# A hybrid encoder layer on eight cores: squares and head gates to VectorE, bias layout and a layer-norm step to ScalarE, output quarters in sequence

## The chip, the cores and the metric

One Trainium2 chip, all 8 of its cores, every core with the same program on its own 128 of the 1024 tokens (and 64 tokens of history in front of them). The cores exchange nothing. The metric is the device time of one execution in microseconds, that of the slowest core; lower is better.

## What is computed

One layer of width 2048, cut to what matters here:

```python
h = rmsnorm(x, norm_g)
ua, va, ga, q, k, v, gb, xc, gc = split(h @ w_in)          # 5120 columns
va = layernorm(gelu(va)) * ln_g + ln_b
ya = gelu(ua) * (per head group: (w_s * mask) @ va + b_s)   # blocks of 128 positions
logits = q @ k.T / 8 + rel_bias[bucket(key - query)]        # window of two 64-chunks
yb = softmax_with_sink(logits) @ v                          # 16 heads, 4 kv heads
yc = (trailing means of xc over 2/4/8/16 tokens - xc) @ w_pool * scale
mix = concat(ya * silu(ga), yb * silu(gb), yc * silu(gc))
out = rmsnorm(x + mix @ w_out, final_g)
```

## The kernel before

The work is a list of 56 **steps**. Each is one block of weights, 512 rows by 512 columns of float32, 1 MB: 40 steps for the ten column groups of `w_in` (kv 0 to 3, xc 4 to 7, q0 8 to 11, q1, va, ua, gb0, gb1, ga, gc) and 16 for the four column quarters o0 to o3 of `w_out`. Every step n goes through the same line: SyncE issues its DMA into one of 6 slots `w_raw` (L265), and before it may do so it waits until VectorE has finished step n-6; ScalarE rounds it to a high part `w_hi` (L413, 4 slots); VectorE subtracts to get the low part `w_lo` (L618, 4 slots); TensorE multiplies high by high, high by low and low by high of weights and tokens (L805 and L812 for kv and xc, L823, L824 and L828 for the others). Steps below 16 and the last five are split into halves or quarters, so 81 pieces in all.

Around this line each engine runs its program in the order in which the code is written. Loops over J (the step that TensorE is at) on ScalarE and VectorE put the other work between the splits, and each engine splits step J+3 at J. What the change touches:

- **Squares.** ScalarE squares x into `x_square` (L421, four pieces of 768 columns). GpSimd's `sum_squares` adds the four pieces and folds the sum (L310 to L312). TensorE sums it over partitions after step 8; ScalarE's root and VectorE's reciprocal give `rstd` and `rstd_row`. VectorE scales `kv_t` by it (L639) at J = 11, and TensorE turns the values after step 13 (L907), which needs that.
- **Bias.** TensorE makes the table of relative biases (L889), ScalarE copies it (L431), GpSimd stores it to DRAM (`rel_table`, L346) after `sum_squares`. SyncE waits for the store behind the weights of step 11 and loads it back, spread over queries, into `bias` (L289). GpSimd adds the mask of the first core (L355, L356). VectorE adds the bias to the scores (L648), reading it with a step of eight elements, backwards.
- **Rows.** One DMA brings four rows (counts, c_scale, ln_g, ln_b) to one partition; GpSimd spreads them over all (L340, a custom instruction).
- **Means.** GpSimd's `pool_rows_of_x` (L318 to L326) makes the trailing means. Behind it in GpSimd's order stand the sinks of score pieces 2 and 3 (L329), for which VectorE waits before it reduces these pieces to their maximum (L654).
- **Layer norm and gates.** GpSimd does the three steps of the layer norm's end on `va` (L378 to L380), then the product of the attention with its gates (L386, two halves). It then spreads `final_g` (L390), and at the end multiplies the output quarters by it (L395).
- **Output.** Quarters o0, o1, o2 go round in turn over the four row blocks (steps 40 to 51), then o3 (52 to 55). After the last step of a quarter VectorE adds x (L719), ScalarE sums its squares (L520), GpSimd weighs it.

## Time and profile before

| what | us |
|---|---|
| runs of the kernel before | 211.46, 210.90, 210.75 (median 210.90) |
| the profiled execution | 209.09 |
| its span on the slowest core, first to last instruction (core 2) | 207.3 |
| spans of the eight cores | 205.4 to 207.3 |
| busy: TensorE, VectorE, ScalarE, GpSimd | 192.1, 174.0, 152.8, 67.7 |
| weights and x moved, mean rate | 62.64 MB, 302 GB/s |

All views below are of core 2, the slowest, in that one execution. A row of a timeline gives start, length, engine, line, operation, tile written and tiles read, the number of instructions merged into it, and in brackets how long the engine idled in front of it and what ended that. TensorE's busy time says little by itself, since its instructions overlap; what counts is the distance from one start to the next.

### The profile page before, as it was taken

The numbers are of one execution on the slowest core, as the hardware profiler recorded it, in microseconds if no ns is written. First come the engines' busy times: TensorE is split into PE (matmuls) and PEld (weight loads), VectorE is DVE, ScalarE is ACT, GpSimd is POOL, SyncE is SP. The second block draws the span as 40 slices with busy tenths as digits, with TensorE's granted clock in tenths as the row PEclk, the third lists the DMA queues.
The fourth block names the chain that finished last, engine by engine and source line by source line (L and its number), as shares of the span: only waits on it lengthen the run. The fifth ranks groups of instructions, "written<-read, shape, count | busy, mean of one in ns | idle before, by whom it ended". The sixth has DMA issues, their size and how long they took to land.

```text
span 207.3 us, 2767 instructions; the slowest of 8 cores (205.4 to 207.3 us)
## 1 busy us (share of the span) xinstructions
PE 192.1 (93%) x1038; PEld 160.0 (77%) x1038; DVE 174.0 (84%) x147; ACT 152.8 (74%) x185; POOL 67.7 (33%) x45
## 2 busy tenths in 40 slices
PE   8779988999998999999999999999989999999950
PEld 7779978998886777867777877877878788888830
DVE  0688899997589999679979988799999968799960
ACT  3769978657279685989798999956849585777750
POOL 1040399600429996003601000894065000000520
PEclk9999999999999999999999999999999999999997
DMA  6999999999999999999999999999999999996006
GB/s 105 294 316 335 317 353 342 347 276 248 304 334 326 360 337 357 340 346 346 334 334 340 351 310 305 334 319 340 340 343 346 316 324 352 343 329 227 16 0 202
DMA packets 13567, 62.64 MB, mean 302 GB/s; under 512 B 1729, under 2 KB 2033, under 8 KB 9073
## 3 DMA queue, kind: packets, MB, share of 16 engines
q1 hardware_dynamic: 13264, 62.40, 91.9%
q8 instruction: 8, 0.13, 0.2%
q10 hardware_dynamic: 194, 0.05, 0.1%
q14 instruction: 5, 0.04, 0.1%
q0 software_dynamic: 96, 0.02, 0.1%
HBM read 61.40 MB, written 1.06 MB: 301 GB/s over the span
## 4 chain that ended last, share of the span: by engine, by line
DMA 28%; DVE 27%; ACT 14%; PE 10%; issue 9%; POOL 6%; SPq 4%; ACTq 0%; POOLq 0%; DVEq 0%
DMA w_raw<-w_dram 24%; DVE w_lo L618 21%; ACT w_hi L413 8%; POOL x_square L310 4%; DMA rel_table<-table_sb 3%; PE rest L823 3%; PE rest L828 3%; PE rest L824 3%; SPq L265 2%; ACT logits L457 1%; DVE y L719 1%; POOL x_square L311 1%; DVE kv_t L639 1%; POOL x_square L312 1%; ACT rest L520 1%
## 5 line engine op out<-in xcount | busy, mean ns | idle before, releaser
L618 DVE TENSOR_TENSOR w_lo<-w_raw,w_hi 128x1024 fp32r<-128x1024 f32 (+2 forms) x81 | 143.9, 1812 | 20.6 <-ACT w_hi L413 20.5
L413 ACT ACTIVATE w_hi<-w_raw 128x1024 fp32r<-128x1024 f32 (+2 forms) x81 | 111.5, 1385 | 35.3 <-DMA w_raw<-w_dram 34.9
L823 PE MATMUL rest<-w_hi,x_split 128*128 128x512 f32 x128 | 51.9, 406 | 0.1
L824 PE MATMUL rest<-w_hi,x_split 128*128 128x512 f32 x128 | 50.1, 391 | 0.0
L828 PE MATMUL rest<-w_lo,x_split 128*128 128x512 f32 x128 | 36.4, 396 | 0.9 <-DVE w_lo L618 0.9
L828 PEld LDWEIGHTS rest<-w_lo,x_split 128*128 128x128 f32 x128 | 23.4, 188 | 8.1 <-DVE w_lo L618 3.4
L823 PEld LDWEIGHTS rest<-w_hi,x_split 128*128 128x128 f32 x128 | 24.0, 188 | 5.4 <-ACT w_hi L413 0.3
L824 PEld LDWEIGHTS rest<-w_hi,x_split 128*128 128x128 f32 x128 | 24.1, 188 | 4.5
L823 PE MATMUL quad<-w_hi,mix_hi 128*128 128x512 f32 x64 | 25.2, 394 | 0.0
L824 PE MATMUL quad<-w_hi,mix_lo 128*128 128x512 f32 x64 | 24.9, 390 | 0.0
L828 PE MATMUL quad<-w_lo,mix_hi 128*128 128x512 f32 x64 | 18.3, 389 | 0.0
L395 POOL TENSOR_TENSOR y<-y,final_g_sb 128x512 f32<-128x512 f32 x3 | 4.5, 1498 | 38.4 <-ACT rest L520 38.4
L805 PE MATMUL rest<-x_split,w_hi 128*128 128x384 f32 x64 | 14.6, 367 | 2.4 <-DVE x_split L610 1.3
L828 PEld LDWEIGHTS quad<-w_lo,mix_hi 128*128 128x128 f32 x64 | 12.0, 188 | 2.5
L805 PEld LDWEIGHTS rest<-x_split,w_hi 128*128 128x128 f32 x64 | 11.8, 206 | 2.8 <-DVE x_split L610 1.4
L824 PEld LDWEIGHTS quad<-w_hi,mix_lo 128*128 128x128 f32 x64 | 12.0, 188 | 2.4
L823 PEld LDWEIGHTS quad<-w_hi,mix_hi 128*128 128x128 f32 x64 | 12.0, 188 | 2.4
L610 DVE SCALAR_TENSOR_TENSOR x_split<-x_raw,consts_sb,x_split 128x192 fp32r<-128x192 f32 x16 | 7.9, 537 | 5.4 <-ACT x_split L403 5.4
L310 POOL TENSOR_TENSOR x_square<-x_square 128x768 f32<-128x768 f32 x3 | 8.2, 2743 | 10.4 <-issue 10.2
L805 PE MATMUL quad<-x_split,w_hi 128*128 128x288 f32 x64 | 10.3, 302 | 0.0
L812 PEld LDWEIGHTS rest<-x_split,w_lo 128*128 128x128 f32 x64 | 9.2, 206 | 0.5 <-DVE w_lo L618 0.4
L812 PE MATMUL rest<-x_split,w_lo 128*128 128x192 f32 x64 | 9.4, 286 | 0.0
(133 smaller groups left out, 198.2 us busy)
## 6 DMA issues: line engine op xcount, KB each, us to landing
w_raw<-w_dram SPq DMA_DIRECT2D x35, 1024.0 KB, 13.5
w_raw<-w_dram SPq DMA_DIRECT2D x38, 512.0 KB, 13.4
w_raw<-w_dram SPq DMA_DIRECT2D x8, 256.0 KB, 8.9
x_raw<-x_t_dram SPq DMA_DIRECT2D x3, 384.0 KB, 10.3
out_dram<-y SPq DMA_DIRECT2D x4, 256.0 KB, 3.6
bias<-rel_table SPq DMA_DIRECT2D x2, 256.0 KB, 7.9
maps_sb<-maps_dram SPq DMA_DIRECT2D x1, 512.0 KB, 14.4
x_raw<-x_t_dram SPq DMA_DIRECT2D x2, 192.0 KB, 4.4
```

The source lines that it names most:

```text
L265: sp.dma_start(w_raw[n % RAW_SLOTS][:, at], piece).then_inc(w_loaded[n % RAW_SLOTS][part], 16)
L310: settle(pool.tensor_tensor(x_square[:, 0:4, :], x_square[:, 0:4, :], x_square[:, 4 * c:4 * c + 4, :], ALU.add))
L311: settle(pool.tensor_tensor(x_square[:, 0:2, :], x_square[:, 0:2, :], x_square[:, 2:4, :], ALU.add))
L395: pool.tensor_tensor(y[:, c, :], y[:, c, :], final_g_sb[:, c, :], ALU.mult).then_inc(y_weighed, 1)
L413: sc.activation(w_hi[n % SPLIT_SLOTS][:, at], w_raw[n % RAW_SLOTS][:, at], ACT.Copy).then_inc(hi_done, 1)
L610: ve.scalar_tensor_tensor(out=x_split[:, k, 1, :], in0=x_raw[:, k, :], scalar=norm_g_sb[:, k:k + 1], in1=x_split[:, k, 0, :].bitcast(F32), ...
L618: ve.tensor_tensor(w_lo[n % SPLIT_SLOTS][:, at], w_raw[n % RAW_SLOTS][:, at], w_hi[n % SPLIT_SLOTS][:, at].bitcast(F32), ALU.subtract).the ...
L805: pe.matmul(banks[:, t, 0:2 * span], w_hi[n % SPLIT_SLOTS][:, at], x_split[:, kt, :, first_token:SPAN], start=kt == 0, stop=False)
L812: mm = pe.matmul(banks[:, t, 0:span], w_lo[n % SPLIT_SLOTS][:, at], x_split[:, kt, 0, first_token:SPAN], start=False, stop=kt == KT - 1)
L823: pe.matmul(bank, high(kt), hi, start=kt == 0 and not begun, stop=False)
L824: pe.matmul(bank, low(kt), hi, start=False, stop=False)
L828: mm = pe.matmul(bank, high(kt), w_lo[n % SPLIT_SLOTS][:, G * k:G * k + G], start=False, stop=kt == KT - 1)
```

## The change

Squares are added on VectorE, in three calls at J = 1, 2, 3 in front of the splits. GpSimd stores the table first, then spreads the rows once VectorE is through step 2. The bias now lands in `bias_raw` (on the place of the logits), and ScalarE lays it out at J = 13, in three copies, so that VectorE reads it in order; one copy adds the mask. GpSimd sets its sinks behind that. The four multiplications by the counts become two. ScalarE does the first step of the layer norm's end at J = 32; VectorE does the gates of the heads at J = 33 and 35. The output steps run o0, o1 in turn (40 to 47), then o2 (48 to 51), then o3.

```diff
 STEPS = tuple((g, c) for g in PROJECTIONS for c in range(4)) + tuple(
-    (g, c) for c in range(4) for g in ("o0", "o1", "o2")) + tuple(("o3", c) for c in range(4))
+    (g, c) for c in range(4) for g in ("o0", "o1")) + tuple((g, c) for g in ("o2", "o3") for c in range(4))
...
+AT_MIX_B = (33, 35)
+AT_LAY = 13
...
-        bias = place("bias", [P, 2, P, HEADS // 2])
+        bias = place("bias", [P, 2, HEADS // 2, P])
+        bias_raw = place("bias_raw", [P, P, HEADS // 2], offset=at_logits)
...
-                for g, src in enumerate((pool_a, pool_b, pool_a, pool_b)):
-                    settle(pool.tensor_tensor(src[:, g, HIST:XC], src[:, g, HIST:XC], inv_sb[:, g, :], ALU.mult))
+                for g, src in enumerate((pool_a, pool_b)):
+                    settle(pool.tensor_tensor(src[:, g::2, HIST:XC], src[:, g::2, HIST:XC], inv_sb[:, g::2, :], ALU.mult))
...
-            all_rows = rows_sb[:].rearrange("p r d -> p (r d)")
-            pool.wait_ge(row_loaded, 16)
-            pool.partition_broadcast(all_rows, all_rows[0:1, :]).then_inc(broadcast_done, 1)
-            pool.wait_ge(broadcast_done, 1)
-
-            sum_squares()
             pool.wait_ge(table_copied, 1)
             for t in range(2):
                 pool.dma_start(table[t].rearrange("(i x) m -> x i m", i=2),
                                table_sb[:, :, HEADS // 2 * t:HEADS // 2 * t + HEADS // 2]).then_inc(table_stored, 16)

+            all_rows = rows_sb[:].rearrange("p r d -> p (r d)")
+            pool.wait_ge(row_loaded, 16)
+            pool.wait_ge(lo_done, split_count(2, 1))
+            pool.partition_broadcast(all_rows, all_rows[0:1, :]).then_inc(broadcast_done, 1)
+            pool.wait_ge(broadcast_done, 1)
+
             pool.wait_ge(consts_loaded, 16)
+            pool.wait_ge(bias_ready, 3)
             for m in range(2):
                 set_sinks(m)
...
-            pool.wait_ge(bias_loaded, 16 * 2)
-            pool.tensor_scalar(bias[:, 0, CHUNK:P, :], bias[:, 1, CHUNK:P, :], mask_sb, None, ALU.add).then_inc(bias_ready, 1)
-            pool.tensor_copy(bias[:, 0, 0:CHUNK, :], bias[:, 1, 0:CHUNK, :]).then_inc(bias_ready, 1)
-            pool.wait_ge(bias_ready, 2)
             pool_rows_of_x()
...
-            pool.wait_ge(ln_inv, 1)
-            settle(pool.tensor_scalar(va[:], va[:], rstd_ln[:], shift_ln[:], ALU.mult, ALU.add))
+            pool.wait_ge(ln_shifted, 1)
             settle(pool.tensor_tensor(va[:], va[:], ln_g_sb, ALU.mult))
             pool.tensor_tensor(va[:], va[:], ln_b_sb, ALU.add).then_inc(ln_done, 1)
             pool.wait_ge(ln_done, 1)

-            for half, i in enumerate(MIX_B):
-                pool.wait_ge(gated[i], 1)
-                pool.wait_ge(attended_done, half + 1)
-                pool.tensor_tensor(mix[i][:], mix[i][:], attended[:, half, :], ALU.mult).then_inc(mixed[i], 1)
...
+            def lay_bias():
+
+                sc.wait_ge(bias_loaded, 16 * 2)
+                raw = bias_raw[:, ::-1, :].rearrange("p s m -> p m s")
+                sc.activation(bias[:, 0, :, 0:CHUNK], raw[:, :, 0:CHUNK], ACT.Identity, bias=mask_sb).then_inc(bias_ready, 1)
+                sc.activation(bias[:, 0, :, CHUNK:P], raw[:, :, CHUNK:P], ACT.Copy).then_inc(bias_ready, 1)
+                sc.activation(bias[:, 1, :, :], raw, ACT.Copy).then_inc(bias_ready, 1)
...
+            def layer_shift():
+                sc.wait_ge(ln_inv, 1)
+                sc.activation(va[:], va[:], ACT.Identity, bias=shift_ln[:], scale=rstd_ln[:]).then_inc(ln_shifted, 1)
...
+            def add_squares(c):
+
+                ve.wait_ge(x_squared, c + 1)
+                settle(ve.tensor_tensor(x_square[:, 0:4, :], x_square[:, 0:4, :], x_square[:, 4 * c:4 * c + 4, :], ALU.add))
+                if c == 3:
+                    settle(ve.tensor_tensor(x_square[:, 0:2, :], x_square[:, 0:2, :], x_square[:, 2:4, :], ALU.add))
+                    ve.tensor_tensor(x_square[:, 0, :], x_square[:, 0, :], x_square[:, 1, :], ALU.add).then_inc(squares_summed, 1)
...
-                                 bias[:, :, ::-1, 2 * m:2 * m + 2].rearrange("p c s a -> p a c s"), ALU.add
+                                 bias[:, :, 2 * m:2 * m + 2, :].rearrange("p c a s -> p a c s"), ALU.add
...
+            def mix_heads(i):
+
+                ve.wait_ge(gated[MIX_B[i]], 1)
+                ve.wait_ge(attended_done, i + 1)
+                ve.tensor_tensor(mix[MIX_B[i]][:], mix[MIX_B[i]][:], attended[:, i, :], ALU.mult).then_inc(mixed[MIX_B[i]], 1)
```

How the order on an engine changes is shown at three places. The first is VectorE while TensorE is at steps 0 to 5; `w_lo_63` is the low part of step 3, `w_lo_60` of step 4, and so on round the four slots. Before:

```order
L610 SCALAR_TENSOR_TENSOR x_split<-x_raw,consts_sb,x_split 128x192 x4
L618 TENSOR_TENSOR w_lo_63<-w_raw_53,w_hi_59 128x1024 x2
L618 TENSOR_TENSOR w_lo_60<-w_raw_54,w_hi_56 128x1024 x2
L618 TENSOR_TENSOR w_lo_61<-w_raw_55,w_hi_57 128x1024 x2
L618 TENSOR_TENSOR w_lo_62<-w_raw_50,w_hi_58 128x1024 x2
```

The same stretch of VectorE after the change, with the lines of the new kernel:

```order
L611 SCALAR_TENSOR_TENSOR x_split<-x_raw,consts_sb,x_split 128x192 x4
L619 TENSOR_TENSOR w_lo_63<-w_raw_53,w_hi_59 128x1024 x2
L625 TENSOR_TENSOR x_square<-x_square 128x768
L619 TENSOR_TENSOR w_lo_60<-w_raw_54,w_hi_56 128x1024 x2
L625 TENSOR_TENSOR x_square<-x_square 128x768
L619 TENSOR_TENSOR w_lo_61<-w_raw_55,w_hi_57 128x1024 x2
L625 TENSOR_TENSOR x_square<-x_square 128x768
L627 TENSOR_TENSOR x_square<-x_square 128x384
L628 TENSOR_TENSOR x_square<-x_square 128x192
L619 TENSOR_TENSOR w_lo_62<-w_raw_50,w_hi_58 128x1024 x2
```

Five additions now stand between the splits of steps 3 and 6.

[...] Before:

```order
L340 ISA
L340 ISA rows_sb<-rows_sb 128x2048 [waits row_loaded]
L310 ISA
L310 TENSOR_TENSOR x_square<-x_square 128x768 [waits x_squared,broadcast_done]
L310 TENSOR_TENSOR x_square<-x_square 128x768 [waits x_squared,pool_settled] x2
L311 TENSOR_TENSOR x_square<-x_square 128x384 [waits pool_settled]
L312 TENSOR_TENSOR x_square<-x_square 128x192 [waits pool_settled]
L346 DMA rel_table<-table_sb 96x2x8 [waits table_copied]
L346 DMA rel_table<-table_sb 96x2x8
L329 COPY logits_67<-consts_sb 128x4 [waits consts_loaded]
L329 COPY logits_68<-consts_sb 128x4
L355 TENSOR_SCALAR bias<-bias,consts_sb 128x512 [waits bias_loaded,sink_set]
```

GpSimd after the change, from the same place to its first row of the means:

```order
L335 DMA rel_table<-table_sb 96x2x8 [waits table_copied]
L335 DMA rel_table<-table_sb 96x2x8
L341 ISA
L341 ISA rows_sb<-rows_sb 128x2048 [waits lo_done,row_loaded]
L324 COPY logits_67<-consts_sb 128x4 [waits bias_ready,consts_loaded,broadcast_done]
L324 COPY logits_68<-consts_sb 128x4
L313 ISA
L313 TENSOR_TENSOR xc_t<-xc_t,rstd_row 128x576 [waits rstd_done,xc_summed,sink_set]
```

The store of the table has moved to the front, and the bare ISA row that stood ahead of the squares to behind the two sinks, which now wait for the laid-out bias.

The third place is ScalarE at J = 12 and 13, after the change; `w_hi_59` is the high part of step 15, `w_hi_56` of step 16. The three rows of `bias` are new there, the others stood in this order before:

```order
L438 ACTIVATE q_71<-rest,score_scale 128x512
L467 ACTIVATE x_own_sb<-quad 128x512
L398 ACTIVATE w_hi_59<-w_raw_53 128x1024 x2
L422 ACTIVATE bias<-bias_raw,consts_sb 128x8x64
L423 ACTIVATE bias<-bias_raw 128x8x64
L424 ACTIVATE bias<-bias_raw 128x1024
L467 ACTIVATE x_own_sb<-quad 128x512
L398 ACTIVATE w_hi_56<-w_raw_54 128x2048
```

The split of step 16 and all behind it now follow the three copies.

## Rows read from the trace of the kernel before

**Rows 1.** The page, rate of the DMAs in 40 slices of 5.18 us.

```profile
GB/s 105 294 316 335 317 353 342 347 276 248 304 334 326 360 337 357 340 346 346 334 334 340 351 310 305 334 319 340 340 343 346 316 324 352 343 329 227 16 0 202
```

**Rows 2.** Timeline of TensorE, 24 to 74 us.

```profile
29.07 1.27 PE L805 MATMUL quad<-x_split,w_hi 128*128 128x288 f32 x8
30.87 1.12 PE L812 MATMUL quad<-x_split,w_lo 128*128 128x144 f32 x8 [0.54 <-DVE w_lo L618]
...
34.61 1.27 PE L805 MATMUL quad<-x_split,w_hi 128*128 128x288 f32 x8
35.72 1.01 PE L812 MATMUL quad<-x_split,w_lo 128*128 128x144 f32 x8
...
66.03 0.66 PE L907 MATMUL rest<-ident,kv_t 128*128 128x128 f32 x4 [0.99 <-DVE kv_t L639]
...
73.56 0.50 PE L823 MATMUL rest<-w_hi,x_split 128*128 128x512 f32 x1
```

**Rows 3.** TensorE's waits, 20 to 165 us: total us, times, longest.

```profile
PE quad L812 <- DVE w_lo L618: 1.1, 2, 0.6
...
PE rest L828 <- DVE w_lo L618: 0.9, 3, 0.4
PE rest L994 <- DVE mix_a L707: 0.6, 1, 0.6
PE rest L994 <- DVE mix_c L701: 0.3, 1, 0.3
```

**Rows 4.** Timeline of VectorE, 24 to 147 us.

```profile
24.01 17.62 DVE L618 TENSOR_TENSOR w_lo<-w_raw,w_hi 128x1024 fp32r<-128x1024 f32 x10 [0.91 <-ACT w_hi L413]
41.55 0.94 DVE L634 TENSOR_TENSOR kv_t<-rest,kv_part 128x768 f32<-128x768 f32 x1
42.42 6.95 DVE L618 TENSOR_TENSOR w_lo<-w_raw,w_hi 128x1024 fp32r<-128x1024 f32 x6
...
64.08 1.89 DVE L639 TENSOR_TENSOR kv_t<-kv_t,rstd_row 128x768 f32<-128x768 f32 x1
...
101.62 0.69 DVE L654 TENSOR_REDUCE row_max<-logits 128x4 f32<-128x516 f32 x1
...
131.07 6.53 DVE L618 TENSOR_TENSOR w_lo<-w_raw,w_hi 128x2048 fp32r<-128x2048 f32 x2 [1.19 <-ACT w_hi L413]
...
138.79 7.79 DVE L618 TENSOR_TENSOR w_lo<-w_raw,w_hi 128x2048 fp32r<-128x2048 f32 x3
```

**Rows 5.** Timeline of GpSimd, whole span.

```profile
11.61 2.30 POOL L340 PARTITION_BROADCAST rows_sb<-rows_sb  x1 [9.70 <-issue]
24.12 8.39 POOL L310 TENSOR_TENSOR x_square<-x_square 128x768 f32<-128x768 f32 x3 [10.21 <-issue]
...
60.90 2.18 POOL L318 TENSOR_TENSOR xc_t<-xc_t,rstd_row 128x576 f32<-128x576 f32 x1 [4.99 <-DVE rstd_row L627]
...
80.37 0.74 POOL L326 TENSOR_TENSOR xc_t<-pool_b,xc_t 128x256 f32<-128x256 f32 x1
...
152.25 5.94 POOL L390 PARTITION_BROADCAST final_g_sb<-final_g_sb  x1 [10.02 <-issue]
```

**Rows 6.** Waits of the whole core: total us, times, longest.

```profile
SPq L289 <- DMA rel_table<-table_sb: 5.6, 1, 5.6
...
DVE y L774 <- POOL y L395: 0.2, 1, 0.2
```

**Rows 7.** Timeline of ScalarE, 21 to 67 us.

```profile
21.10 0.17 ACT L431 ACTIVATE table_sb<-quad 96x32 f32<-96x32 f32 x1
...
65.14 2.21 ACT L413 ACTIVATE w_hi<-w_raw 128x1024 fp32r<-128x1024 f32 x2
```

**Rows 8.** ScalarE's waits, 67 to 84 us.

```profile
ACT w_hi L413 <- DMA w_raw<-w_dram: 4.9, 4, 1.7
```

**Rows 9.** VectorE's groups by shape: busy us, mean ns, idle before.

```profile
L648 DVE TENSOR_TENSOR logits<-quad,bias 128x512 f32<-128x512 f32 x4 | 4.5, 1133 | 0.0
...
L668 DVE TENSOR_TENSOR attended<-quad,row_inv 128x512 f32<-128x512 f32 x2 | 1.4, 692 | 0.1
```

More of the change, by code:

```diff
@@ L236, in build @@
         va_done, early_copied, ua_done, ln_stats, ln_root = sem("va_done"), sem("early_copied"), sem("ua_done"), sem("ln_stats"), sem("ln_root")
-        ln_inv, ln_done = sem("ln_inv"), sem("ln_done")
+        ln_inv, ln_shifted, ln_done = sem("ln_inv"), sem("ln_shifted"), sem("ln_done")
         sgu_made, sgu_gated = sem("sgu_made"), sem("sgu_gated")
@@ L288, in _ @@
                     for t in range(2):
-                        sp.dma_start(bias[CHUNK * t:CHUNK * t + CHUNK, 1, :, :].rearrange("p s m -> p (s m)"),
+                        sp.dma_start(bias_raw[CHUNK * t:CHUNK * t + CHUNK, :, :].rearrange("p s m -> p (s m)"),
                                      bass.AP(table.tensor, REL * (HEADS // 2) * t, [[HEADS // 2, CHUNK], [1, P * HEADS // 2]])
@@ L304, in settle @@
                 pool.wait_ge(pool_settled, settled[0])
-            def sum_squares():
-                for c in range(1, 4):
-                    pool.wait_ge(x_squared, c + 1)
-                    settle(pool.tensor_tensor(x_square[:, 0:4, :], x_square[:, 0:4, :], x_square[:, 4 * c:4 * c + 4, :], ALU.add))
-                settle(pool.tensor_tensor(x_square[:, 0:2, :], x_square[:, 0:2, :], x_square[:, 2:4, :], ALU.add))
-                pool.tensor_tensor(x_square[:, 0, :], x_square[:, 0, :], x_square[:, 1, :], ALU.add).then_inc(squares_summed, 1)
             def pool_rows_of_x():
@@ L381, in _ @@
             pool.wait_ge(ln_done, 1)
-            for half, i in enumerate(MIX_B):
-                pool.wait_ge(gated[i], 1)
-                pool.wait_ge(attended_done, half + 1)
-                pool.tensor_tensor(mix[i][:], mix[i][:], attended[:, half, :], ALU.mult).then_inc(mixed[i], 1)
-            for i in MIX_B:
-                pool.wait_ge(mixed[i], 1)
             pool.wait_ge(final_g_loaded, 16)
@@ L550, in _ @@
                     kv_low()
+                if J == AT_LAY:
+                    lay_bias()
                 if J == AT_V_TURN + 1:
@@ L574, in _ @@
                     layer_root()
+                if J == AT_LN + 2:
+                    layer_shift()
                 if J == last_step("xc") + 1:
@@ L643, in softmax_scores @@
                 if m == 0:
-                    ve.wait_ge(bias_ready, 2)
+                    ve.wait_ge(bias_ready, 3)
                 if m >= 2:
@@ L732, in _ @@
                         x_lo(k)
+                if J in (1, 2, 3):
+                    add_squares(J)
                 if J == AT_ROOTS:
@@ L754, in _ @@
                     gate_sgu()
+                for i in range(2):
+                    if J == AT_MIX_B[i]:
+                        mix_heads(i)
                 if J == AT_MIX[0]:
```

## The prediction, made before the changed kernel was run

> **What bounds the kernel now.** I read the DMA rates first, then TensorE's starts and waits, then what the engine that it waited for was held by.
>
> The DMAs run at about 340 GB/s nearly throughout; they fall off at the start, in slices 9 to 11 of the 40 (276, 248, 304 GB/s, 41 to 57 us) and a little in slices 24 and 25 [rows 1]. Against 340 the three middle slices lose (64 + 92 + 36) / 340 x 5.18 = 2.9 us of transfers. The reader should see that this is one hole, not a low rate.
>
> TensorE is close to continuous. From 20 to 165 us it waits 1.1 + 1.0 + 0.9 + 0.6 + 0.3 = 3.9 us in all, each time for VectorE [rows 2, 3]. So two things run level: TensorE's own work and the weight stream that feeds it. Time can only be won by closing TensorE's waits, and only as far as the weights come earlier as well.
>
> Why VectorE is late: from 24 us ten low splits take 17.62 us; the next six, with GpSimd quiet, take 6.95, or 1.16 each [rows 4]. Ten would be 11.6, so 6.0 us are lost, just where GpSimd adds the squares (24.1 to 32.5 us, and two smaller folds behind) [rows 5]. The scaling of the keys at 64.08 takes 1.89 against 0.94 for the same shape at 41.55 [rows 4]; GpSimd began its means at 60.9 [rows 5]. [...]
>
> Why the stream has its hole: SyncE stood 5.6 us at the load of the bias, waiting for the table's store [rows 6]; all weights from step 12 on are behind it.
>
> **The change, part by part.**
>
> *Squares.* GpSimd's additions go. VectorE gets three additions of 768 columns at 0.94 [rows 4] and, by columns, 0.5 and 0.3, with gaps 3.6 to 3.8 us. Its ten splits and these then take 11.6 + 3.7 = 15.3 us instead of 17.6. What counts more is where: the additions stand between splits, so step 4's first low half can be ready at 24.0 + 3 x 1.16 + 0.94 = 28.4, against 30.9 when TensorE's wait for it ended. TensorE's pair at 29.07 started its second half 1.80 us later; the undisturbed pair at 34.61 needs 1.11 [rows 2]. That is 0.69 us for a wait shown as 0.54, and there are two such (1.1 us together [rows 3]): 1.4 us gained.
>
> *Rows spread at step 2.* The spread takes 2.3 us and started 9.70 us after GpSimd's last instruction [rows 5]. Behind the store of the table (copied at 21.3 us [rows 7]) and such a pause it falls at about 33 us, beside the last squares or step 6's low part: 0 to 2.3 us for VectorE there. Without waiting, VectorE would be through steps 3 to 5 and the squares at 24.0 + 6 x 1.16 + 3.7 = 34.7, and through step 6's first half at 35.9, or 38.2 with the whole spread in between. TensorE did two pairs from 29.07 to 34.61, so 4.14 without the 1.4 us; two steps later, at 37.3, it starts step 6 and needs that half 1.1 later, at 38.4. Just hidden: I take 0, and up to 0.5 lost. What the spread frees at 11.6 us is time in which VectorE mostly waits for the first weights; nothing is counted.
>
> *Table stored early.* The store is issued once the table is copied, at 21.3 us [rows 7], instead of behind the squares (after 32.5 [rows 5]): at least 11 us sooner, against a wait of 5.6. That wait goes. The stream then gains what the hole cost: 2.9 us from step 12 on. This is no term by itself; it is the cover for the others.
>
> *Keys.* The means can no longer start at 60.9, so the scaling takes 0.94, and its step comes 2.9 us earlier. TensorE's wait of 0.99 [rows 2] goes; with the same surplus as above (0.15) that is 1.15 us.
>
> *Bias laid out on ScalarE.* Three copies of 512, 512 and 1024 elements. From below: ScalarE's 1024 in order take 1.1 [rows 7], so 2.2. From above: VectorE's addition with this very read, a step of 32 bytes, takes 1.133 where a like one takes 0.692 [rows 9], 0.86 ns more per element, so 2.2 + 1.8 = 4.0. I take 4.0, the same access. It stands before step 16's split. ScalarE waits 4.9 us for weights between 67 and 84 [rows 8], so it is caught up within four steps; TensorE may wait up to 0.6 at step 16, which I leave to the range. In return VectorE's four score additions each shed up to 0.44 us.
>
> [...]
>
> *Means and sinks.* They come later now. Bias laid out at 67.35 - 2.9 + 4.0 = 68.4 at the latest (66.6 at the earliest); the sinks 0.4 to 1.8; then the pause that GpSimd shows at each change between custom and ordinary instructions: 9.7, 10.2, 10.0 us [rows 5], now on its path. The means took 20.2 us (60.9 to 81.1 [rows 5]), two multiplications fewer perhaps 18. Sum: 95 to 101 us. VectorE needs the sink of piece 2 at 101.62 [rows 4], minus the 2.6 gained by then: 99.0. It fits, narrowly: a rival below. [...]
>
> *Gates on VectorE, first layer-norm step on ScalarE.* At 131 us two splits of 2048 took 6.53 and at 138.8 three took 7.79 [rows 4], beside GpSimd's five multiplications; at 2 x 1.16 each, less one start, so about 2.2, five take 11.0, and 3.3 us are lost. VectorE gets two products of 0.69 [rows 9]; two of the five multiplications stay, by their number 1.3 of the 3.3. Net 3.3 - 1.3 - 1.4 = 0.6 us sooner at the waits for `mix_a` and `mix_c` (0.9 us [rows 3]). The final spread moves from 152 to about 143 with its cost. Bounds 0 and 0.6; I take 0.3. ScalarE's extra 0.6 us is inside its waits for weights.
>
> *Output order.* TensorE's work is the same. Two additions, two sums of squares and two weighings leave the last steps for steps 47 to 50. At the end VectorE waited 0.2 us for the last weighing [rows 6]: 0.2 gained.
>
> **Sum.** 1.4 + 1.15 + 0.3 + 0.2 = 3.05 us, covered by the stream's 2.9 except for the last term, which lies behind it. On the profiled execution 209.1 - 3.05 = 206.0. The median of the runs is 210.9, 1.8 above it; carried over, 210.9 - 3.05 = 207.8.
>
> **Rivals.**
>
> *More goes.* If the low splits stay ahead everywhere, the other waits (0.9 + 0.6 + 0.3) go too, with the surplus about 2.4 us: 3.05 + 2.4 - 0.3 = 5.1, 205.8. For it: VectorE sheds up to 1.8 us of score additions. Against it: those splits wait for ScalarE and the weights, which move by 2.9 and no more.
>
> *The sinks come late.* At 100.5 us or later VectorE stands at L654, with the low splits of the next steps behind it, and TensorE waits for these. 1 to 2 us: 207.8 + 1.7 = 209.5. The means also now run beside the score additions and the splits of steps 19 to 22, where TensorE already waited.
>
> *Nothing moves.* If the weights do not come earlier (the DMAs already saturated by the other cores), TensorE only waits elsewhere: 210.9. Against it: the hole follows SyncE's wait.
>
> *Slower, through the bias on ScalarE.* It decides when step 16's split ends after the time at which TensorE now begins that step, 73.6 us [rows 2]. The copies start at 64.4; 73.6 - 64.4, less 2.2 for the split (two halves [rows 7]) and 0.6 for a copy of 512 ahead of it, leaves 6.3 us, or 3.1 ns per element against 2.2 in VectorE's row. At 5 ns they take 10.2 us: 3.9 over, less about 1.3 of later waits that vanish: 213.5. [...]
>
> **How the numbers follow.** The forecast (2 to 4 us less) 0.58; more goes 0.14; late sinks 0.16; nothing 0.06; slower 0.06. The likeliest gives 207.8. The range 205.9 to 209.8 takes in most of "more goes" and of "late sinks", and leaves out some 0.17. Differences within 0.3% (0.6 us) cannot be told from none. Faster: 0.58 + 0.14 + 0.15 = 0.87; same 0.07; slower 0.06.
>
> **What would show it.** Right: the ten splits from 24 us and five additions end by 40 us; SyncE no longer waits at the bias; slices 9 to 11 at 330 GB/s or more; no wait of TensorE at 31 and 34 us nor before the turned values, which start near 63.4; GpSimd's means start between 77 and 81. Wrong: copies of the bias above 4 us; VectorE idle ahead of the maximum of piece 2; a wait of TensorE at step 6 behind the spread; the turn of `mix_c` at 163.0 less than 2 us earlier.

## The result, and the profile after

The changed kernel takes 211.8 us (median of 12 runs, 211.2 to 213.5), the kernel before 210.7 (12 runs, 209.5 to 211.5). The ratio is 1.0067, 95% interval 1.0046 to 1.0088: slower by 0.7%, where 1.5% less was forecast. The profiled execution took 211.6 us. All medians and ratios leave out slow executions, nearly all of which show a lower granted clock on some cores (0.80 to 0.95), and three of the experiments ran on a chip that granted every kernel 0.9 of the clock (0.87 to 0.93 by core), the kernel before too, so that only their ratios compare with the others. The rows are those of the slowest core, number 6, unless another is named.

Where the forecast looked first, the profile of this core is much as forecast. The first rows are TensorE's timeline where [rows 2] showed the waits of step 4 (start, busy us, engine, line, operation, tiles and shape, count, the idle time before it); the next ones are VectorE's over the same time, beside [rows 4].

```profile
28.75 1.28 PE L825 MATMUL quad<-x_split,w_hi 128*128 128x288 f32 x8
29.86 1.01 PE L832 MATMUL quad<-x_split,w_lo 128*128 128x144 f32 x8
30.71 1.27 PE L825 MATMUL quad<-x_split,w_hi 128*128 128x288 f32 x8
...
38.08 1.12 PE L832 MATMUL quad<-x_split,w_lo 128*128 128x144 f32 x8 [0.17 <-DVE w_lo L619]
```

```profile
28.82 0.95 DVE L625 TENSOR_TENSOR x_square<-x_square 128x768 f32<-128x768 f32 x1
...
33.11 0.95 DVE L625 TENSOR_TENSOR x_square<-x_square 128x768 f32<-128x768 f32 x1
34.09 2.40 DVE L627 TENSOR_TENSOR x_square<-x_square 128x384 f32<-128x384 f32 x1
36.53 0.36 DVE L628 TENSOR_TENSOR x_square<-x_square 128x192 f32<-128x192 f32 x1
36.81 4.62 DVE L619 TENSOR_TENSOR w_lo<-w_raw,w_hi 128x1024 fp32r<-128x1024 f32 x4
...
63.05 0.95 DVE L648 TENSOR_TENSOR kv_t<-kv_t,rstd_row 128x768 f32<-128x768 f32 x1
```

Pairs of TensorE follow one another in 1.96 us (28.75 to 30.71) without a wait; only step 6 waits 0.17, behind the fold of 384 columns, which took 2.40 beside GpSimd's spread of the rows (33.58 to 36.22 us); on the six cores where the two do not overlap it took 0.56. The keys are scaled in 0.95 us, and VectorE's four score additions, which now read the bias in order, take 0.68 us each in place of 1.13, both as forecast.

The eight cores differ, however. In the kernel before, four of them waited for low parts at 20 to 46 us (0.6 to 1.1 us together) and four did not. In the changed kernel four wait there, 0.2 to 0.9 us each.

The loss is in one row. TensorE's waits from 20 to 165 us (total, times, longest), to be read beside [rows 3]:

```profile
PE quad L949 <- ACT q_t L443: 4.0, 1, 4.0
PE quad L886 <- DVE xc_t L704: 1.0, 1, 1.0
PE rest L1014 <- DVE mix_a L722: 0.6, 1, 0.6
PE quad L832 <- DVE w_lo L619: 0.2, 1, 0.2
```

All eight cores have the first row, with 3.5 to 4.0 us. The second is new too and takes part of the early gain back; it comes up again below. ScalarE's timeline shows what `q_t` waited for:

```profile
66.75 1.06 ACT L398 ACTIVATE w_hi<-w_raw 128x1024 fp32r<-128x1024 f32 x1 [0.18 <-DMA w_raw<-w_dram]
67.72 1.27 ACT L422 ACTIVATE bias<-bias_raw,consts_sb 128x512 f32<-128x512 f32 x1
68.90 1.16 ACT L423 ACTIVATE bias<-bias_raw 128x512 f32<-128x512 f32 x1
69.96 2.09 ACT L424 ACTIVATE bias<-bias_raw 128x1024 f32<-128x1024 f32 x1
71.96 0.57 ACT L467 ACTIVATE x_own_sb<-quad 128x512 f32<-128x512 f32 x1
72.44 1.90 ACT L398 ACTIVATE w_hi<-w_raw 128x2048 fp32r<-128x2048 f32 x1
74.23 0.58 ACT L433 ACTIVATE v_band<-rest 128x512 f32<-128x512 f32 x1
74.71 0.64 ACT L443 ACTIVATE q_t<-rest 128x256 f32<-128x256 f32 x2
```

The three copies take 4.2 us, 67.72 to 71.96. Behind them in ScalarE's order stand `x_own_sb`, step 16's split, `v_band` and then `q_t`, for which the scores of piece 0 have been ready since step 15 ended at about 71.1. The stretches behind the wait (us, TensorE busy and instructions, granted clock, DMA share, GB/s) show a second loss:

```profile
65.00:70.00 5.00, 5.00 (x26) 1.00 0.98 342
70.00:75.00 5.00, 1.13 (x5) 0.97 1.00 347
75.00:80.00 5.00, 4.87 (x17) 0.50 1.00 318
80.00:85.00 5.00, 5.00 (x22) 0.84 0.98 331
```

The reader is to see 1.00 before the wait, 0.50 for five microseconds after it, and a matmul of 512 columns at 0.63 us in place of 0.39:

```profile
76.88 0.63 PE L844 MATMUL rest<-w_hi,x_split 128*128 128x512 f32 x1
...
81.81 0.39 PE L844 MATMUL rest<-w_hi,x_split 128*128 128x512 f32 x1
```

Seven of eight cores fell to between 0.50 and 0.68 there; core 4 stayed at 1.00. From the first scores to the second, all cores took 9.5 us in the kernel before. Core 4 still takes 9.5, the seven others 11.0 to 12.5: that is what the clock costs there. It does not last: core 4 ends no earlier than the others (TensorE at 201.0 us, median 200.2).

The DMA rates, to be read beside [rows 1] (slices of 5.23 us), say that the hole did not close: 307, 243, 313 GB/s in slices 9 to 11 in place of 276, 248, 304, or 2.4 us lost in place of 2.9. The means of the eight cores are 261 GB/s from 44 to 52 us and 322 from 52 to 60, where the kernel before has 254 and 329.

```profile
GB/s 131 293 320 340 330 304 349 327 307 243 313 329 342 348 323 327 359 333 340 348 324 338 343 327 335 337 334 323 329 317 315 335 323 352 328 311 196 5 0 201
```

SyncE's wait for the table [rows 6] is gone all the same. The load of the bias by its tile, in the kernel before (core 2) and in the changed one: the two issues (ns of one, first and last start), and the times from issue to landing.

```profile
L289 SPq DMA_DIRECT2D bias<-rel_table x2: 508/553/598, 43.7 to 44.2; - x2
...
DMA to landing us min/median/max: 6.4/7.9/9.3
```

```profile
L292 SPq DMA_DIRECT2D bias_raw<-rel_table x2: 536/614/693, 34.1 to 34.7; - x2
...
DMA to landing us min/median/max: 16.3/17.8/19.3
```

Issued 9.6 us earlier, the bias landed at the same time: 43.7 + 6.4 and 44.2 + 9.3 are 50.1 and 53.5 us, 34.1 + 16.3 and 34.7 + 19.3 are 50.4 and 54.0. By these landings, 16.3 to 19.3 us after the issue, the queue held some 17 us of weights (an estimate); SyncE's 5.6 us [rows 6] had been spent against that stock. That they had cost nothing is tested below.

GpSimd's timeline holds the means, to be read beside [rows 5]. The pause in front of them is the longest of the eight cores; the others have 9.9 to 14.7 us.

```profile
72.23 0.32 POOL L324 COPY logits<-consts_sb 128x4 f32<-128x4 f32 x2 [36.01 <-ACT bias L424]
87.54 1.41 POOL L313 TENSOR_TENSOR xc_t<-xc_t,rstd_row 128x576 f32<-128x576 f32 x1 [14.99 <-issue]
```

Medians of the eight cores, from the timelines of each core, show where time was won and lost. "Step 12" is ScalarE's first split of that step, that is, when its weights were there.

| us | q0 starts | step 12 | values turned | scores 0 | scores 1 | scores 3 | spatial mix | TensorE ends |
|---|---|---|---|---|---|---|---|---|
| before | 45.8 | 54.2 | 64.8 | 71.7 | 81.2 | 102.3 | 141.0 | 198.4 |
| after | 45.0 | 54.9 | 64.0 | 74.5 | 85.7 | 105.5 | 143.2 | 200.2 |

TensorE is 0.8 us ahead until 64, 2.8 behind at the first scores, 4.5 behind at the second (the clock), and makes up 2.7 by the end. Part of that can be read off: from 82 to 141 us TensorE's matmuls waited 0.5 to 1.2 us for low parts on each core of the kernel before. In the changed kernel the splits had got ahead while TensorE stood, and those waits are gone on the seven cores that lost the clock; core 4, which kept it, still has 0.5.

### The profile page after: what moved, and what is told of

It reads as the page before. It is cut to its first block, busy times and chain, and to the rows that moved or that the text cites. A ratio compares the mean times of both kernels' runs of the same rounds, so it can differ in the third digit from the quotient of the medians.

```text
span 209.1 us, 2766 instructions; the slowest of 8 cores (207.8 to 209.1 us)
## 1 busy us (share of the span) xinstructions
PE 192.8 (92%) x1038; PEld 163.2 (78%) x1038; DVE 166.7 (80%) x154; ACT 156.4 (75%) x189; POOL 36.4 (17%) x33
## 2 busy tenths in 40 slices
DMA packets 13566, 62.63 MB, mean 299 GB/s; under 512 B 1729, under 2 KB 2033, under 8 KB 9073
## 4 chain that ended last, share of the span: by engine, by line
PE 56%; DMA 19%; DVE 9%; ACT 5%; SPq 5%; issue 3%; ACTq 0%
DMA w_raw<-w_dram 19%; PE rest L843 10%; PE rest L844 10%; PE rest L848 9%; PE quad L843 7%; PE quad L844 7%; PE quad L848 7%; DVE w_lo L619 6%; SPq L268 3%; ACT w_hi L398 2%; PE quad L949 2%; PE quad L971 1%; DVE x_square L627 1%; PE quad L959 1%; ACT bias L424 1%
## 5 line engine op out<-in xcount | busy, mean ns | idle before, releaser
L619 DVE TENSOR_TENSOR w_lo<-w_raw,w_hi 128x1024 fp32r<-128x1024 f32 (+2 forms) x81 | 133.5, 1680 | 28.6 <-ACT w_hi L398 28.2
L398 ACT ACTIVATE w_hi<-w_raw 128x1024 fp32r<-128x1024 f32 (+2 forms) x81 | 109.9, 1382 | 24.3 <-DMA w_raw<-w_dram 23.0
L843 PE MATMUL rest<-w_hi,x_split 128*128 128x512 f32 x128 | 52.9, 413 | 0.0
L844 PE MATMUL rest<-w_hi,x_split 128*128 128x512 f32 x128 | 51.0, 398 | 0.0
L843 PEld LDWEIGHTS rest<-w_hi,x_split 128*128 128x128 f32 x128 | 24.7, 193 | 5.4 <-issue 0.2
L848 PEld LDWEIGHTS rest<-w_lo,x_split 128*128 128x128 f32 x128 | 24.6, 192 | 5.5
L844 PEld LDWEIGHTS rest<-w_hi,x_split 128*128 128x128 f32 x128 | 24.7, 193 | 4.7
L825 PE MATMUL rest<-x_split,w_hi 128*128 128x384 f32 x64 | 15.2, 380 | 2.3 <-ACT w_hi L398 2.3
L380 POOL TENSOR_TENSOR y<-y,final_g_sb 128x512 f32<-128x512 f32 x3 | 3.9, 1308 | 43.6 <-ACT rest L517 43.6
L504 ACT ACTIVATE mix_hi<-rest 128x512 fp32r<-128x512 f32 x4 | 2.4, 600 | 10.0 <-PE rest L1014 10.0
L611 DVE SCALAR_TENSOR_TENSOR x_split<-x_raw,consts_sb,x_split 128x192 fp32r<-128x192 f32 x16 | 6.0, 416 | 4.8 <-ACT x_split L388 4.8
L825 PEld LDWEIGHTS quad<-x_split,w_hi 128*128 128x128 f32 x64 | 8.9, 190 | 0.0
```

What stands on the lines that cost most here:

```text
L380: pool.tensor_tensor(y[:, c, :], y[:, c, :], final_g_sb[:, c, :], ALU.mult).then_inc(y_weighed, 1)
L398: sc.activation(w_hi[n % SPLIT_SLOTS][:, at], w_raw[n % RAW_SLOTS][:, at], ACT.Copy).then_inc(hi_done, 1)
L504: sc.activation(mix_hi[:, 4 * i:4 * i + 4, :].rearrange("p t s -> p (t s)"), side[i % 2], ACT.Copy).then_inc(mix_hi_done, 1)
L611: ve.scalar_tensor_tensor(out=x_split[:, k, 1, :], in0=x_raw[:, k, :], scalar=norm_g_sb[:, k:k + 1], in1=x_split[:, k, 0, :].bitcast(F32), ...
L619: ve.tensor_tensor(w_lo[n % SPLIT_SLOTS][:, at], w_raw[n % RAW_SLOTS][:, at], w_hi[n % SPLIT_SLOTS][:, at].bitcast(F32), ALU.subtract).the ...
L825: pe.matmul(banks[:, t, 0:2 * span], w_hi[n % SPLIT_SLOTS][:, at], x_split[:, kt, :, first_token:SPAN], start=kt == 0, stop=False)
```

## The experiments

Times are ratios to runs of the kernel before on the same chip, with 95% intervals; 0.3% is 0.6 us.

### Is it the bias? Four variants

**The bias put back, the rest kept.** Load in place, mask and copy on GpSimd, strided read on VectorE:

```diff
-                if J == AT_LAY:
-                    lay_bias()
+            pool.tensor_scalar(bias[:, 0, CHUNK:P, :], bias[:, 1, CHUNK:P, :], mask_sb, None, ALU.add).then_inc(bias_ready, 1)
+            pool.tensor_copy(bias[:, 0, 0:CHUNK, :], bias[:, 1, 0:CHUNK, :]).then_inc(bias_ready, 1)
```

> The changed kernel with the bias alone as it was before: loaded in place, mask and copy on GpSimd, strided read in VectorE's four score additions. Theory A: no wait at the first scores, the granted clock stays at 1.00 from 70 to 90 us, 207.5 to 209.5 us, although GpSimd's means start near 61 us again and stretch the scaling of the keys. Theory B: 211 us or more, since squares, spread, gates and output order are all still there.

Measured: 0.999 (0.995 to 1.003), from four runs. The wait for `q_t` is gone and the clock stays at 1.00 from 65 to 85 us. So the bias makes the kernel slower; but what is left gains nothing either, which theory A had not expected.

```profile
PE quad L877 <- DVE xc_t L695: 1.7, 1, 1.7
PE rest L918 <- DVE kv_t L639: 0.7, 1, 0.7
PE rest L1005 <- DVE mix_a L713: 0.6, 1, 0.6
PE rest L839 <- DVE w_lo L610: 0.5, 2, 0.3
```

The new wait for `xc_t`, at about 53 us, is to be kept in mind: VectorE reaches that sum only behind a low split that waits for weights.

**The bias alone.** The kernel before with the changed kernel's `lay_bias`, its load and its read, nothing else.

> The kernel before with only the bias moved to ScalarE. Theory A: copies at 67.3 to 71.7 us, q_t at about 75, TensorE 2.5 to 4 us without work at the first scores, the clock lower after it; the keys win back about 1, since the means start late: 212 to 214.5 us. Theory B: 210 to 211.3, the copies cost nothing that counts.

Measured: 1.005 (1.002 to 1.008). The direction is theory A's; the size, 1.0 us, is below the least that was expected (1.3). All cores wait 2.2 to 3.4 us for `q_t`; on core 6:

```profile
PE quad L938 <- ACT q_t L457: 3.4, 1, 3.4
```

Its first scores come at 73.3 and its second at 84.2 (medians), 1.6 and 3.0 later than before; by the spatial mix 0.8 is left. Most of the loss is given back, which the expectation had left out. Here too the cores separate: two kept the clock at 1.00 and took 9.5 us from the first scores to the second, the six others took 11.0 to 11.1.

**The same copies, reading in order:**

```diff
-                raw = bias_raw[:, ::-1, :].rearrange("p s m -> p m s")
+                raw = bias_raw[:].rearrange("p s m -> p (s m)").rearrange("p (m s) -> p m s", s=P)
```

> The changed kernel, whose three bias copies on ScalarE read their source in order instead of at a step of 32 bytes (so the bias values are wrong). Theory A (the copies stand ahead of q_t on ScalarE, and TensorE waits for q_t): the copies take 2.2 to 2.4 us instead of 4.4, TensorE's wait at the first scores falls from 4.0 to about 2, the clock afterwards stays low for a shorter time or not at all, and the kernel takes 208.5 to 210 us. Theory B (the loss lies in other parts: the late means, the layer norm, the order of the output; the wait only shows time that was lost anyway): 211.2 to 212.4, as the changed kernel.

Measured: 1.006 (1.002 to 1.010), from four runs: 211.6 us, not the 208.5 to 210 of theory A. The first loss shrank as theory A has it: 0.71, 0.62 and 1.04 us for the copies, so that the step of 32 bytes had nearly doubled them, a wait of 1.1 to 1.9 us for `q_t` on the eight cores, the first scores at 71.7, and the clock at 1.00 throughout from 70 to 85 us on five of eight cores.

```profile
67.78 0.71 ACT L422 ACTIVATE bias<-bias_raw,consts_sb 128x512 f32<-128x512 f32 x1
68.39 0.62 ACT L423 ACTIVATE bias<-bias_raw 128x512 f32<-128x512 f32 x1
68.91 1.04 ACT L424 ACTIVATE bias<-bias_raw 128x1024 f32<-128x1024 f32 x1
```

At the spatial mix this variant is 0.5 us behind the kernel before, where the changed kernel is 2.2. Then it loses another 1.0, and the rows of core 7 show where. GpSimd's spread of `final_g`, which the change moved forward, now runs beside VectorE's split ahead of `mix_a`:

```profile
148.37 2.30 POOL L375 PARTITION_BROADCAST final_g_sb<-final_g_sb  x1 [12.18 <-issue]
```

```profile
148.59 4.09 DVE L619 TENSOR_TENSOR w_lo<-w_raw,w_hi 128x2048 fp32r<-128x2048 f32 x1
152.60 0.68 DVE L722 TENSOR_TENSOR mix_a<-mix_a,ua 128x512 f32<-128x512 f32 x1
```

That split takes 2.28 us on all cores of the kernel before, where the spread starts 0.4 to 1.7 us behind the split's start. Here it takes 2.62 to 4.09 on seven cores, and on the eighth the product takes 2.65 in place of 0.68. TensorE waits 0.6 to 2.2 us for `mix_a`, where both the kernel before and the changed kernel wait 0.6 to 0.7. With the bias put back, four of eight cores wait 1.0 to 2.0. No run moves the spread alone, so this is read from the traces and not shown by an experiment.

**The copies behind `q_t`**, at `AT_LAY = 14` and after `copy_queries`:

> The changed kernel with the three bias copies behind the copies of q_t in ScalarE's order, one step later; nothing else. If only the place ahead of q_t costs: TensorE's wait at the first scores falls below 0.5 us and no other takes its place, 209.5 to 210.5 us, about as before. If ScalarE has no 4.4 us to spare there (theory A in its wider form): the wait moves to the high half of step 17 with 2 to 3.5 us, the clock falls after it, and the kernel stays 0.3 to 0.8% slower than before.

Measured: 1.004 (1.002 to 1.007), on the chip with 0.9 of the clock (219.3 us before). The wait moved, as the wider form of theory A has it (core 2):

```profile
PE rest L843 <- ACT w_hi L398: 2.3, 1, 2.3
PE quad L949 <- ACT q_t L443: 0.9, 1, 0.9
```

On the eight cores it is 1.1 to 2.6 us for the high part, 0 to 1.0 for `q_t`, a little less than expected, and from 80 to 85 us the granted clock is 0.81 on one core and 1.00 on the seven others. So it is not the place ahead of `q_t` alone: in either place TensorE waits for 4.2 us of copies in a piece. Copies spread over several steps were not tried.

### Why did the rest gain nothing? The stream

**Is TensorE or the stream the bound late?** Half of step 30's weights not loaded, in the kernel before:

```diff
+                if n == 30:
+                    to, piece = to[:, 0:W // 2], piece[:, 0:W // 2]
```

> The kernel before with only half of step 30's weights loaded (512 KB less; the other half is what the slot held, so the output is wrong); no other work changes. Theory S (the weight stream bounds the kernel): 512 KB at 340 GB/s are 1.5 us, and the time falls by 1.2 to 1.7. Rival T (TensorE's own work and waits bound it): within 0.3 us of before.

Measured: 0.9997 (0.998 to 1.002). At step 30, whose split starts at about 114 us, the stream is not the bound; theory S fails there.

**Does the load of the bias make the hole?** `AT_BIAS` 14 in place of 11 in the kernel before:

> The kernel before with the bias loaded behind step 14's weights instead of step 11's; the table is stored by then, so SyncE waits less. If the bias load makes the hole, the hole moves with it, to about 55 to 62 us, and the total is within 0.6 us of before; if SyncE's wait makes it, it closes, and the kernel may be 1 to 2.9 us faster; if neither does, it stays at 44 to 52.

Measured: 1.001 (0.998 to 1.004). The hole went with the load: 299 GB/s from 44 to 52 us and 286 from 52 to 60 (mean of eight cores) in place of 254 and 329. SyncE waited for no table any more, and the time stayed. So the load makes the hole, and SyncE's wait does not.

**Is it the small source?** The kernel before, whose load reads contiguous weights in rows of the same 4 KB:

```diff
-  bass.AP(table.tensor, REL * (HEADS // 2) * t, [[HEADS // 2, CHUNK], [1, P * HEADS // 2]])
+  bass.AP(w.tensor, 2 * P * W + CHUNK * P * HEADS // 2 * t, [[P * HEADS // 2, CHUNK], [1, P * HEADS // 2]])
```

> The kernel before, whose bias load reads contiguous weights instead of the table of 6 KB a half (so the bias values are wrong); SyncE still waits for the table. Theory C1 (the small source slows the packets): by 60 us about 0.4 MB more have been moved than before, as where the changed kernel was given this source, and the time falls by 0.8 to 1.6 us. Prediction's own reading (the wait of SyncE makes the hole): no change.

Measured: 0.997 (0.994 to 1.0005). Slices 9 to 12 of its page:

```profile
GB/s 115 269 340 324 326 334 362 334 284 258 365 341 322 364 332 350 335 334 340 339 343 340 323 312 324 358 337 332 329 343 331 324 331 346 343 321 188 2 0 203
```

The dip of slices 9 and 10 stays, but 365 and 341 follow where [rows 1] has 304 and 334. Added up over the windows of eight cores, 0.4 MB or 1.2 us more have been moved by 60 us, and the first scores come 0.7 us earlier, the spatial mix 0.9. The same source in the changed kernel:

> The changed kernel, whose bias load reads the same number of bytes in the same rows of 4 KB from a contiguous half megabyte of the weights instead of 128 times from the table of 6 KB a half (so the bias values are wrong). Theory C (re-reading one small region of DRAM makes the packets slow, and that is the hole of slices 9 to 11): landing in 12 us or less instead of 17.8, 44 to 52 us at 310 GB/s or more instead of about 260, step 12's weights 1 to 2 us earlier, the time 0 to 1.5 us lower. Rival D (the half megabyte itself, or the order of SyncE's issues, makes the hole): rates and landing as in the changed kernel, same time.

Measured: 1.001 (0.998 to 1.004), where the changed kernel had 1.007, with a wait for `q_t` of 2.1 to 2.9 us still in it on the four cores that kept a clock of 0.96 or more. Two expectations were wrong: the bias landed after 15 to 18 us, since the queue sets that, as above, and from 44 to 52 us the rate was 273 GB/s, not 310.

**One load over all 128 partitions**, in the kernel before:

```diff
-                    for t in range(2):
...
+                    sp.dma_start(bias[:, 1, :, :].rearrange("p s m -> p (s m)"),
+                                 bass.AP(table.tensor, 0, [[REL * (HEADS // 2), 2], [HEADS // 2, CHUNK], [1, P * HEADS // 2]])
+                                 ).then_inc(bias_loaded, 16)
```

> The kernel before, the bias loaded by one DMA over 128 partitions instead of two over 64 each; same bytes, same rows, all else equal, SyncE's wait for the table too. Theory C2 (the hole comes from loads that write only half of the partitions): 44 to 52 us at 300 GB/s or more instead of 255, the kernel 1 to 2.5 us faster. Rivals C1 (the small source) and D (the place in the queue, the wait): same rates, within 0.5 us of before.

Measured: 1.051 (1.048 to 1.055), which none of the theories had. Step 12's weights came 13.6 us later than in the kernel before (medians). On core 1 ScalarE idled 15.86 us in front of them, and TensorE waited 9.4:

```profile
66.53 1.06 ACT L412 ACTIVATE w_hi<-w_raw 128x1024 fp32r<-128x1024 f32 x1 [15.86 <-DMA w_raw<-w_dram]
```

```profile
PE rest L822 <- ACT w_hi L412: 9.4, 1, 9.4
```

The pages count 13537 packets, 1699 of them under 512 bytes, where the kernel before has 13567 and 1729: 30 small ones fewer. In the trace of the kernel before, SyncE's queue has 1488 packets of 4 bytes for its 93 DMAs, 16 for each, as many as the 16 DMA engines of the page; here it has 1458 for 92, which leaves 2 for this load if the 91 others keep their 16. And from 67 to 74 us every core has a mean of 1.95 to 2.04 packets of 4 KB in flight, the size of the bias's rows and of the half steps of weights up to step 15, beside up to 14.2 of the 8 KB of the weights from step 16 on; in the kernel before none of 4 KB is in flight then. So two engines carried half a megabyte, and the weights behind it on these two waited. The variant below with 32 groups of rows fits: it has 1472 packets of 4 bytes for 92 DMAs, 16 for its one load too (on the pages 1745 small packets, against 1761 for the same kernel with two loads).

### Does the early gain show when the hole is smaller?

**The means held until the keys are scaled**, on top of the variant with the bias put back (`pool.wait_ge(kv_made, 1)` ahead of the means):

> The changed kernel with the bias as before, and GpSimd's means held until the keys are scaled; the load of the bias reads the one small table. If the keys' scaling beside the means is what keeps the earlier squares from showing, TensorE's wait of about 1 us at the turned values goes and the time falls by 0.5 to 1.0 us against before (0.995 to 0.998). Theory H: the hole has taken the lead already, so 0.997 to 1.001.

Measured: 0.999 (0.997 to 1.001), as theory H has it. With the bias put back, all eight cores waited 0.2 to 1.1 us for the keys; here none does, and the time is the same. **The same with the contiguous source** (on the chip with 0.9 of the clock):

> The changed kernel with the bias as before, the means held until the keys are scaled, and the bias load reading contiguous weights (so the bias values are wrong). Theory H in its strong form (the weights of steps 12 to 20 set the time there, whatever TensorE has won by 45 us): step 12 arrives as in the kernel before with this source, and the time is that one's, 0.995 to 0.999 of before. If the early gain adds to it: 0.990 to 0.994.

Measured: 0.997 (0.994 to 1.000). With the early gain (here) and without it (0.997, above), the quieter source is worth the same, as the strong form has it, as far as intervals of 0.3% to either side can tell. The medians of three variants on the other chips:

| us | q0 starts | step 12 | values turned | scores 0 | scores 1 | scores 3 | spatial mix |
|---|---|---|---|---|---|---|---|
| bias put back | 44.5 | 54.2 | 65.2 | 72.3 | 81.9 | 102.8 | 140.8 |
| means held too | 44.9 | 54.8 | 64.2 | 71.5 | 81.0 | 102.7 | 141.2 |
| before, other source | 46.2 | 53.6 | 64.5 | 71.0 | 80.5 | 101.2 | 140.1 |

With the bias put back, TensorE starts q0 0.9 to 1.3 us earlier than before; step 12's weights are no earlier, and by the scores it is even. On the way some cores wait for `xc_t`, 1.7 us at most with the bias put back and 2.4 with the means held, which no core of the kernel before does.

**Copies of the table in DRAM**, so that the load reads the table and not weights: 16 copies, neighbouring rows from the same copy,

> The changed kernel with the bias as before (mask on GpSimd, strided read on VectorE), and its load taken from 16 copies of the table in DRAM, four rows of each half from each copy. Theory H (the hole at 44 to 57 us swallows what the earlier squares win, and half of the hole is the small source): by 60 us the stream is about 1.2 us ahead of before, the values are turned at about 64.0 instead of 65.2 without the copies, and the kernel takes 0.8 to 1.8 us less than before (0.991 to 0.996). Rival R (the squares win nothing that lasts, or reading the table 16 times into the copies costs as much): 0.997 or more.

with the means held,

> Both: 16 copies of the table as the source of the bias, and the means held until the keys are scaled; else the changed kernel with the bias as before. Theory H: the values are turned at 62.5 to 63.5 us, and the kernel takes 1.2 to 2.5 us less than before (0.988 to 0.994). Rival R: 0.996 or more.

and in one load with 32 groups of rows:

> As the kernel with copies and held means, but the bias comes in one load over all 128 partitions, whose rows fall into 32 groups, so that all 16 engines carry it. Theory C2 (a load into half of the partitions is slow): 46 to 52 us at 300 GB/s or more instead of about 250, and another 0.5 to 1.2 us less. If the half of the partitions is no cause: rates and time as with two loads. If a load is spread by its outermost dimension, this one lands as fast as the two did, unlike the single load with two groups of rows.

Measured: 1.0005 (0.998 to 1.003), 1.001 (0.999 to 1.004) and 1.001 (0.998 to 1.003): rival R. The 16 copies cost 0.2 MB read and 0.2 MB written. From 32 to 40 us the rates fall to 293, 289 and 297 GB/s in place of 342, and that is as much as the load wins back. It is not the bytes of the copies, however: with four copies, in the next variant, the rate there is 292 to 295 all the same. One load into all partitions changes nothing, so the half of the partitions is no cause; and with 32 groups it does no harm either: it landed 15.9 to 19.8 us after its issue, the two loads of the first variant 14.1 to 19.2.

**Fewer copies**, means held, neighbouring rows from different copies:

```diff
+COPIES = 4
...
+                pool.dma_start(bass.AP(tables.tensor, COPIES * EACH * t, [[EACH // 16, 16], [EACH, COPIES], [1, EACH // 16]]),
+                               bass.AP(table.tensor, EACH * t, [[EACH // 16, 16], [0, COPIES], [1, EACH // 16]])).then_inc(table_spread, 16)
```

> The changed kernel with the bias as before and the means held until the keys are scaled, the bias loaded from four copies of the table in DRAM, neighbouring rows from different copies. The copying is 0.1 MB, 0.3 us of the stream, where 16 copies cost about 1. If four copies are as quiet as many, the stream is 0.6 to 0.9 us ahead at 60 us and the kernel takes 0.4 to 1.0 us less than before (0.995 to 0.998); if they are as slow as the one table, 1.000 to 1.002.

> The kernel with four copies of the table once more. If the quieter source counts as in the kernel before with contiguous weights as source (0.997), less 0.3 us for the copying: 0.996 to 0.999, the weights of step 13 to 20 some 0.5 to 0.9 us earlier than with one table. If its 0.994 was the low clock of that chip: 0.999 to 1.001.

> The same with two copies: each is read 32 times a half instead of 16. If the packets are slow because many reads fall on one small place, the gain of four copies halves or is gone: 0.998 to 1.001, the stream at 60 us 0 to 0.5 us ahead of before.

Measured: four copies 0.994 (0.990 to 0.998) on the chip with 0.9 of the clock, from three runs, and 0.997 (0.994 to 0.9997) on another; two copies 0.994 (0.991 to 0.997), 209.0 us against 210.2. Two copies are not worse than four, against the expectation. This last is the fastest kernel of the study that leaves nothing out: faster than the kernel before by 0.6%, and so than the changed one. Its windows (core 6):

```profile
32.00:40.00 8.00, 8.00 (x67) 1.00 1.00 308
44.00:52.00 8.00, 8.00 (x45) 1.00 1.01 264
52.00:60.00 8.00, 7.57 (x38) 1.00 1.02 360
```

The dip at 44 to 52 us is as deep as ever (264, and 263 on this core before); 52 to 60 is at 360, where it was 323. Two things changed at once from 16 copies to four, the number and that neighbouring rows now come from different copies. Since two copies do no worse than four, the second may be what counts, as neighbouring rows of one table overlap in all but 32 bytes; no run separates them.

## Why the prediction was wrong, by its steps

*Bias laid out on ScalarE: the step that turned the sign.* Its size was right, 4.0 us against 4.2. That it hides ("caught up within four steps", at most 0.6 us of TensorE) was wrong, twice over: TensorE waited 3.5 to 4.0 us. It asked only whether step 16's split would be late, and left out `q_t`, which stands two places further behind in ScalarE's order and for which TensorE waits sooner. And it let the copies start at 64.4, where they started at 67.7: that start leaned on a stream 2.9 us earlier. ScalarE's waits for weights [rows 8] were no stock of free time: they come one at a time, 1.7 us the longest, and the copies stood in one piece. The slower rival looked at the right place, but at step 16's split in place of `q_t`, and put the deciding point at 6.3 us of copies; with 2.2 us of them, in the variant that reads in order, TensorE still waited. Shown by putting the bias back (1.007 to 0.999), by the bias alone (1.005) and by moving it (1.004, the wait elsewhere).

*Table stored early: the step that lost the cover.* The wait of SyncE went, the store came early, and the stream gained nothing. The prediction took a wait in the queue that issues for a gap in the queue that moves bytes. Two things in the profile could have told: the landing times above, and the page's share of the DMA engines, which stood at 9 tenths or more in those very slices. They were slow, not idle: busy for 0.94 to 1.00 of the time from 44 to 52 us, at 254 GB/s. Shown by the load that took the hole with it when it was moved.

*Squares and keys.* Right on the slowest core, too large for the eight: the waits of step 4 went, but four cores never had them, and q0 started 0.8 us earlier in the medians, where 1.4 were counted. The keys took 0.95, but the wait for them, counted at 1.15, had been 0 to 1.0 us by core, 0.3 in the median. VectorE's splits and additions ended at 41.4 us, not by 40, as some splits waited for ScalarE. Without the 2.9 us of stream the gain had nowhere to go: between 50 and 60 us TensorE reaches weights that come when they came before. "TensorE only waits elsewhere: 210.9" was a rival at 0.06, and it is what the change does without its bias.

*Rows spread.* TensorE waited 0.2 to 0.9 us for a low part on four cores, on two of them more than the bound of 0.5. *Means and sinks.* The pause was 9.9 to 15.0 us by core in place of 10, so the means started at 81.2 to 87.5, not at 77 to 81. On seven cores VectorE waited 0.3 to 2.0 us for the sink of piece 2, and TensorE waited at most 0.2 us for a low part between 95 and 140 us. That rival's first half is there, at almost no price.

*Gates, layer norm, output order.* 0.3 and 0.2 us were counted. The wait for `mix_c` (0.3) went, that for `mix_a` (0.6) stayed; the final spread that moved forward stands beside the split ahead of it. They were not tried one by one; with squares and spread they come to 0.999.

*Its own signs.* All four that it named for being wrong came: copies of 4.2 us, VectorE idle ahead of piece 2, the wait at step 6, and the turn of `mix_c` at 165.4 in place of 163.0. Only the first belongs to the loss of `q_t`.

**What stays open.** Another source than the one table brings the rate after 52 us back. The dip from 44 to 52 moves with the load, but hardly filled with any source or shape of load (265 to 286 GB/s against 254); its cause was not found. Why two copies do as well as four is open too, and what the final spread costs by itself. Why the 2.7 us come back after the stall is shown only in part, by the waits for low parts that vanish.

## What to carry to other kernels

When work is moved to an engine that "waits 4.9 us there", list every instruction that stands behind the new piece in that engine's order, with the time at which its reader wants it; the first reader decides, not the next split. A wait of the issuing queue cost nothing here while the DMAs still had work: compare the landing, not the issue. A stall closed ahead of a point where the stream sets the time was worth nothing until that point moved. And a wait read on the slowest core is not the wait of the other seven: look at all of them before it goes into a sum.

## What the runs showed of the hardware

- A load of half a megabyte whose source had a slowest dimension of 2 entries left 2 packets of 4 bytes and made the next step's weights 13.6 us later; with 32 entries it left 16 and the kernel lost nothing (1.051 against 1.001).
- 128 rows of 4 KB read from a table of 6 KB a half slowed the DMAs after it: 329 GB/s from 52 to 60 us, against 369 from contiguous weights and 365 from two copies (means of eight cores).
- Behind TensorE's wait for `q_t` the granted clock stood at 0.50 to 0.68 from 75 to 80 us on seven of eight cores. These took 11.0 to 12.5 us from the first scores to the second, the core that kept 1.00 took 9.5, and it ended no earlier.
- ScalarE's copies at a step of 32 bytes took 1.27, 1.16 and 2.09 us, in order 0.71, 0.62 and 1.04. VectorE's addition that reads the bias took 1.13 at that step, 0.68 in order. These are factors of 1.7 to 2.0.
- GpSimd paused 9.9 to 15.0 us by core between the sinks' copies and the first multiplication of the means, where the three pauses of [rows 5] were about 10.
- A low split of 2048 columns took 2.28 us alone and up to 4.09 beside GpSimd's spread of one row over all partitions (2.3 us).
